# Seven quarter products for each pair of gate blocks, and the conditioning vectors made by column groups

**Profiler page.** How to read it: one execution, slowest core, us unless ns; L and a number is a source line. 1 busy time by engine, 2 the same in 40 slices (tenths; PEclk the granted TensorE clock), 3 DMA queues, 4 the chain that set the end, 5 groups by cost and what they waited for, 6 DMA issues and landing times.

```text
span 2100.0 us, 25029 instructions
## 1 busy us (share of the span) xinstructions
PE 2010.4 (96%) x9957; PEld 1348.4 (64%) x9957; DVE 964.4 (46%) x2068; ACT 486.3 (23%) x778; POOL 140.3 (7%) x198
## 2 busy tenths in 40 slices
PE   6999999999999998999889999999999999999995
PEld 3787776677767786333457877766677677853333
DVE  1136118667766776111172350286677316651116
ACT  1241103433420001111143411134334200101112
POOL 2000000000010003000030000000000000020001
PEclk8999999999999999999999999999999999989998
DMA  9691112324243515998671111124232422369994
GB/s 371 217 333 48 33 51 72 126 90 141 74 163 128 211 54 206 357 365 331 250 267 60 61 50 32 50 73 143 82 133 72 170 81 100 119 229 355 368 341 171
DMA packets 169509, 345.31 MB, mean 164 GB/s; under 512 B 10865, under 2 KB 124081, under 8 KB 159729
## 3 DMA queue, kind: packets, MB, share of 16 engines
q1 hardware_dynamic: 141712, 248.97, 33.5%
q0 software_dynamic: 21024, 72.00, 9.3%
q10 hardware_dynamic: 6656, 22.71, 2.7%
HBM read 286.17 MB, written 60.10 MB: 165 GB/s over the span
## 4 chain that ended last, share of the span: by engine, by line
PE 83%; DMA 8%; DVE 6%; ACT 1%; issue 1%; POOL 1%; SPq 0%; POOLq 0%; DVEq 0%; ACTq 0%
PE PS L1044 78%; DMA store<-in_expert_w_up_dram 4%; PE PS L1048 4%; DMA ar<-in_ada_w_dram 1%; DVE ar L1725 1%; DMA mg<-rows_h,idxi 1%; DMA xr<-out_y_dram 1%; DVE xr L549 1%; ACT store L1514 0%; POOL rows L1016 0%; DMA mg<-rows,posi 0%; DVE store L1725 0%; ACT ar L1514 0%; DMA store<-rows,posi 0%; PE PS L558 0%
## 5 line engine op out<-in xcount | busy, mean ns | idle before, releaser
L1044 PE MATMUL PS<-store 128*128 128x320 f32 (+2 forms) x4192 | 1102.0, 424 | 2.6 <-DVE ar L1725 1.7
L1044 PEld LDWEIGHTS PS<-store 128*128 128x128 f32 (+1 forms) x4192 | 780.7, 189 | 297.1 <-issue 19.1
L1044 PE MATMUL PS<-store,mg 128*64 (+2 forms) x2152 | 499.1, 536 | 22.1 <-DMA store<-in_expert_w_up_dram 12.3
L1044 PEld LDWEIGHTS PS<-store,mg 128*64 128x64 f32 (+1 forms) x2152 | 233.6, 155 | 236.7 <-issue 211.9
L549 DVE SCALAR_TENSOR_TENSOR xr<-store,cs,xr 128x256 f32<-128x256 f32 x560 | 246.7, 482 | 10.0
L1514 ACT ACTIVATE xr<-PS 128x256 f32<-128x256 f32 (+1 forms) x108 | 56.1, 525 | 554.8 <-PE PS L1044 554.8
L1514 ACT ACTIVATE ar<-PS 128x640 f32<-128x640 f32 (+4 forms) x131 | 86.8, 694 | 373.1 <-PE PS L1048 188.9
L1725 DVE TENSOR_TENSOR mg<-PS,mg 128x256 f32<-128x256 f32 x33 | 14.0, 425 | 317.4 <-ACT mg L1514 317.4
L1514 ACT ACT_TABLE_LOAD x112 | 143.7, 1283 | 2.0
L1725 DVE TENSOR_TENSOR ar<-PS,xr 128x640 f32<-128x640 f32 x32 | 26.4, 825 | 153.2 <-PE PS L1044 153.2
L1514 ACT ACTIVATE mg<-PS 128x256 f32<-128x256 f32 x66 | 25.4, 384 | 241.6 <-PE PS L1044 223.3
(11 more groups left out here) (249 smaller groups left out, 1408.1 us busy)
## 6 DMA issues: line engine op xcount, KB each, us to landing
store<-in_w_in_dram SPq DMA_DIRECT2D x50, 1024.0 KB, 7.3
store<-in_ada_w_dram SPq DMA_DIRECT2D x43, 1024.0 KB, 5.0
store<-in_expert_w_gate_dram SPq DMA_DIRECT2D x33, 1024.0 KB, 8.5
store<-in_expert_w_up_dram SPq DMA_DIRECT2D x33, 1024.0 KB, 10.8
store<-in_expert_w_down_dram SPq DMA_DIRECT2D x33, 1024.0 KB, 5.6
rows<-const POOLq DMA_DIRECT2D x2, 8960.0 KB, 36.4
rows<-ar ACTq DMA_DIRECT2D x33, 512.0 KB, 8.9
mg<-rows SPq DMA_DIRECT2D x27, 512.0 KB, 11.9
```

The lines of the kernel that those rows point to most:

```text
L1044: return nc.tensor.matmul(out, lhsT, rhs, start=start, stop=stop, skip_group_check=True)
```

**Starting point.**

- time, median of 3 runs: 2102.02 us (2101.32 to 2102.88)
- span of the profiled execution: 2100.0 us
- PE, matmuls: 2010.4 us busy, 96%
- PE, weight loads (beside the matmuls): 1348.4 us, 64%
- DVE: 964.4 us, 46%
- ACT: 486.3 us, 23%
- POOL: 140.3 us, 7%
- mean DMA rate: 164 GB/s
- the chain that ended last: PE 83%, DMA 8%, DVE 6%

**Computes.**

```python
D_MODEL, DEPTH, N_BRANCH, BRANCH_W = 1024, 2, 3, 512

# in each layer, for the 640 tokens (TOK; HALF is 320); two conditions: context and latent
mod = (silu(cond) @ ada_w + ada_b)[:, None, :]          # ada_w is 1024 x 6144
sh_a, sc_a, gt_a, sh_m, sc_m, gt_m = split(mod, 6)
h = x * (1 + sc_a) + sh_a
mg = (h @ w_in)[..., -3 * D_MODEL:]                     # the gate columns, 1024 x 3072
proj = einsum('blnc,ncd->blnd', stack([br_a, br_b, br_c], axis=2), w_branch)
gates = sigmoid(mg).reshape(B, L, 3, D_MODEL)
y = sum(gates * proj, axis=2) @ w_out
```

**Patch.** The gate blocks are made two at a time. The pair's 1024 x 256 weights are cut in quarters (4 slices of rows by 128 columns) and so are the 1024 x 640 tokens (4 slices by 320). Instead of eight quarter products of 4 matmuls there are seven, of sums and differences of the quarters. The tokens' sums are made once for each layer by VectorE; those of the weights by VectorE for each pair, in four operations 512 elements wide, one of them into a place of its own and three over the block. Partial results stay in PSUM while ScalarE copies them out, and VectorE adds the copies to others; the sigmoid then runs from SBUF. Steps are ordered anew, in pairs: the gates of a pair stand beside one pair of heads, its branch blocks beside a later one.

For the conditioning vectors VectorE's row sums are gone. A block is now 256 rows by 1024 columns; the two conditions stand in a padded 128 x 32 array for each slice of rows, and TensorE multiplies it with four stretches of 256 columns, each into its own group of 32 columns of the array (PSUM partitions), for two slices of rows: 8 matmuls for each block. The sums of four blocks add up in SBUF, and the next layer's two vectors are turned feature by feature by two transposes each. The ring has five places; the sixth holds sums. The head means stand at the pairs of heads 0 and 2 behind the gates, and so do the rotations.

```diff
-MOD_FIRST, MOD_ALL = 8, 24
-RING = 6
+VECTORS, MOD_PARTS = 6, 4
+RING = 5
+HOME_PARTS = 6
 ...
 def merge_step(m):
 
-    n, r = divmod(m, 8)
-    return r // 4, (1, 0, 2)[n], r % 4
-
-def gate_beside(u):
+    run, q = divmod(m, 4)
+    half, n = ((0, 1), (0, 0), (1, 1), (1, 0), (0, 2), (1, 2))[run]
+    return half, n, q
+
+def gates_beside(u):
 
     if u < 12:
-        return u
-    return 12 + (u - 12) // 2 if u % 2 == 0 else None
-
-def branch_beside(u):
-
-    if u < 12:
-        return u
-    return 12 + (u - 12) // 2 if u % 2 else None
+        return u if u % 2 == 0 else None
+    return {13: 12, 16: 14, 19: 16}.get(u)
+
+def branches_beside(u):
+
+    if u < 11:
+        return (u - 1, u) if u % 2 else ()
+    return {11: (10,), 12: (11,), 14: (12,), 15: (13,), 17: (14,), 18: (15,)}.get(u, ())
+
+MERGE_LATE = 16
+
+def next_pair(branches):
+
+    return next((m + 1 for m in branches if m % 2 and m + 1 < MERGE_STEPS), None)
 
 def heads_beside(u):
 
-    return {2: (0, 1), 5: (2, 3)}.get(u, ())
+    return {0: (0, 1), 2: (2, 3)}.get(u, ())
 
 ...
+        QUARTER = 4 * HALF
+
+        def quarter(ap):
+            return ap.rearrange("p (k t) -> p k t", k=4)
+
+        h11, h12, h21, h22 = (h3[:, 4 * i:4 * i + 4, HALF * j:HALF * (j + 1)] for i in range(2) for j in range(2))
+        ht4 = quarter(beside[:, 0:QUARTER])
+        ws1 = beside[:, QUARTER:QUARTER + 512].rearrange("p (k c) -> p k c", k=4)
+        ht12 = [[quarter(mg[:, QUARTER * (2 + i):QUARTER * (3 + i)]) for i in range(2)],
+                [quarter(xr[:, QUARTER * (2 + i):QUARTER * (3 + i)]) for i in range(2)]]
 ...
-                    return A["ada_w"][next_layer if name[1] < MOD_FIRST else l, :, 256 * name[1]:256 * (name[1] + 1)].rearrange("(k p) c -> p k c", p=P)
+                    rows = slice(256 * name[2], 256 * (name[2] + 1))
+                    return A["ada_w"][next_layer if name[1] < 2 else l, rows, D * name[1]:D * (name[1] + 1)].rearrange("(k p) c -> p k c", p=P)
 ...
-                def modulation(m, b):
-
-                    ps = on.wait_slot(pe, ("mod", b))
-                    pe.wait_ge(on.acc_ready, m + 1)
-                    if b < MOD_FIRST:
-                        last = column_sums(ps, acc[b % 2])
-                    else:
-                        for c in range(2):
-                            last = mm(ps[GROUP * c:GROUP * (c + 1), 0:256], cst("ones")[:, 0:GROUP], acc[b % 2][:, 256 * c:256 * (c + 1)], True, True)
+                def modulation(v, part):
+
+                    ps = on.wait_slot(pe, ("mod", v, part))
+                    w = view(on.wait_block(pe, ("ada", v, part)), 2)
+                    for k in range(2):
+                        for j in range(4):
+                            last = mm(ps[32 * j:32 * (j + 1), 0:256], cond_wide[:, 32 * (2 * part + k):32 * (2 * part + k + 1)],
+                                      w[:, k, 256 * j:256 * (j + 1)], k == 0, k == 1)
                     last.then_inc(on.filled, 1)
 
-                def gate(m):
+                def vector_turned(v):
+
+                    on.wait_moved(pe, ("mod", v, MOD_PARTS - 1))
+                    ps = on.wait_slot(pe, ("turn", v))
+                    for h in range(2):
+                        last = turn(ps[:, P * h:P * (h + 1)], mod_acc[v % 2][:, P * h:P * (h + 1)])
+                    last.then_inc(on.filled, 1)
+
+                def product(out, w, h, first, last_one):
+
+                    for k in range(4):
+                        last = mm(out, w[:, k, :], h[:, k, :], first and k == 0, last_one and k == 3)
+                    return last
+
+                def gates(m):
 
                     half, n, q = merge_step(m)
                     w = view(on.wait_block(pe, ("mg", half, n, q // 2)), KD)
-                    feature_major(("gate", half, n, q), w, h3, slice(P * (q % 2), P * (q % 2) + P))
+                    turn1, turn2 = ht12[m // 8 > 0]
+                    x = on.wait_slot(pe, ("gate", half, n, q))
+                    left, right = x[:, 0:HALF], x[:, 512:512 + HALF]
+                    product(left, w[:, 0:4, 0:P], h11, True, True).then_inc(on.product, 1)
+                    product(right, w[:, 4:8, 0:P], h21, True, True).then_inc(on.product, 1)
+                    y = on.wait_slot(pe, ("gate", half, n, q + 1))
+                    low, high = y[:, 0:HALF], y[:, 512:512 + HALF]
+                    pe.wait_ge(on.summed, weights_summed(m, 0))
+                    if m == 8:
+                        pe.wait_ge(on.kept, kept_count(4, 0))
+                    product(low, ws1, turn1, True, True).then_inc(on.product, 1)
+                    pe.wait_ge(on.summed, weights_summed(m, 1))
+                    pe.wait_ge(on.kept, kept_count(m, 1))
+                    product(left, w[:, 0:4, 0:P], turn2, False, True).then_inc(on.product, 1)
+                    product(high, w[:, 4:8, P:2 * P], ht4, True, True)
+                    pe.wait_ge(on.kept, kept_count(m, 3))
+                    product(left, w[:, 0:4, P:2 * P], h12, False, True).then_inc(on.filled, 1)
+                    product(low, w[:, 4:8, 0:P], h22, False, True).then_inc(on.filled, 1)
 ...
+                pe.wait_ge(on.cond_ready, 1)
                 for u in range(UNITS // 2):
                     if u == 4:
                         pe.wait_ge(on.rope_ready, 6)
                         on.wait_moved(pe, ("kcT",))
                     scores(u)
+                    if gates_beside(u) is not None:
+                        gates(gates_beside(u))
 ...
+                    for m in branches_beside(u):
+                        branch(m)
                     for head in heads_beside(u):
                         head_squares(head)
-                    if gate_beside(u) is not None:
-                        gate(gate_beside(u))
                     for c in rot_beside(u):
                         swapped(c)
 ...
+                def gate_parts(m):
+
+                    half, n, q = merge_step(m)
+                    pair = m // 2
+                    x, y = on.slot(("gate", half, n, q)), on.slot(("gate", half, n, q + 1))
+                    act.wait_ge(on.product, 4 * pair + 1)
+                    if m:
+                        on.wait_moved(act, ("proj",) + merge_step(m - 1))
+                    f(sig[0][:, 0:HALF], x[:, 0:HALF], ACT.Copy).then_inc(on.kept, 1)
+                    act.wait_ge(on.product, 4 * pair + 3)
+                    f(sig[1][:, HALF:TOK], y[:, 0:HALF], ACT.Copy).then_inc(on.kept, 1)
+                    act.wait_ge(on.product, 4 * pair + 4)
+                    f(sig[0][:, HALF:TOK], x[:, 0:HALF], ACT.Copy).then_inc(on.kept, 1)
+
+                def gates_opened(m):
+
+                    half, n, q = merge_step(m)
+                    x = on.wait_filled(act, ("gate", half, n, q))
+                    f(sig[1][:, 0:HALF], x[:, 0:HALF], ACT.Copy).then_inc(on.gate_ready, 1)
+                    act.wait_ge(on.gate_ready, 5 * (m // 2) + 3)
+                    for i in range(2):
+                        f(sig[i], sig[i], ACT.Sigmoid).then_inc(on.gate_ready, 1)
 ...
+                        if (p, t) == (PAIRS - 1, T - 1):
+                            turn1, turn2 = ht12[0]
+                            tt(turn1, h12, h11, ALU.subtract).then_inc(on.summed, 1)
+                            dve.wait_ge(on.summed, 1)
+                            tt(turn2, h22, turn1, ALU.subtract).then_inc(on.summed, 1)
+                            dve.wait_ge(on.summed, 2)
+                            tt(ht4, h21, turn2, ALU.subtract).then_inc(on.summed, 1)
+
+                def weights_summed_first(m):
+
+                    half, n, q = merge_step(m)
+                    w = on.wait_block(dve, ("mg", half, n, q // 2)).rearrange("p (k c) -> p k c", k=KD)
+                    if m:
+                        on.wait_filled(dve, ("gate",) + merge_step(m - 1))
+                    tt(ws1, w[:, 0:4, P:2 * P], w[:, 4:8, P:2 * P], ALU.add)
+                    tt(w[:, 0:4, P:2 * P], w[:, 0:4, 0:P], w[:, 0:4, P:2 * P], ALU.subtract).then_inc(on.summed, 1)
+
+                def weights_summed_second(m):
+
+                    half, n, q = merge_step(m)
+                    w = on.ring_slot(("mg", half, n, q // 2)).rearrange("p (k c) -> p k c", k=KD)
+                    dve.wait_ge(on.summed, weights_summed(m, 0))
+                    dve.wait_ge(on.product, 4 * (m // 2) + 1)
+                    step(tt(w[:, 0:4, 0:P], ws1, w[:, 0:4, 0:P], ALU.subtract))
+
+                def weights_summed_last(m):
+
+                    half, n, q = merge_step(m)
+                    w = on.ring_slot(("mg", half, n, q // 2)).rearrange("p (k c) -> p k c", k=KD)
+                    dve.wait_ge(on.product, 4 * (m // 2) + 2)
+                    tt(w[:, 4:8, 0:P], w[:, 4:8, 0:P], w[:, 0:4, 0:P], ALU.subtract).then_inc(on.summed, 1)
+
+                def gate_parts_added(m, part):
+
+                    half, n, q = merge_step(m)
+                    pair = m // 2
```

(196 more changed lines are left out.)

101 lines of the change are left out of this document (50 added, 51 removed).

**Outcome.** The edit cost 1.6% of the run time.

The changed kernel takes 2139.06 us (median of 4 runs, 2136.54 to 2140.25), the kernel before 2102.45 us (4 runs). The ratio is 1.0165, with a 95% interval of 1.0152 to 1.0178: about 35 us slower, where 2067 us were forecast.

What follows compares the result with a forecast made beforehand. The prediction took TensorE to bound the kernel where the change acts; 2102 - 53 (gate matmuls) + 16 (conditioning blocks) + 3 (new waits) = 2068 us. It predicted 2067 us, range 2055 to 2084.

Steps and rivals of the forecast that it cites:

- from group to group with hardly a gap: In the merge TensorE was said to run its matmul groups nearly without gaps while VectorE and ScalarE wait for it.
- the term for new waits: Waits for weight sums, copies out of PSUM and, at the start of the pairs of heads, padded conditions: 3 us in all.
- The chance of 0.04 for a slower kernel: Strongest way: column groups not overlapping, 3.5 us a conditioning block, 116 us more, about 2165 us; chance of slower 0.04.
- The saving: Gate blocks in both layers' merges: each of 24 pairs loses 4 matmuls of 0.55 us, 52.7 us, all on the path.
- The conditioning blocks: Matmuls for 40 conditioning blocks, about 1.0 us each, 40 us against 24 us for the old ones: +16 us.
- lost its row sums as expected: VectorE loses row sums of 6.38 us a block, gains some 5 us a pair, and stays off the path.

Runs made afterwards that it cites:

- the order undone: The changed kernel with rotations and head means moved ahead of the gate and branch blocks beside pairs of heads 0, 1 and 2: 2090.02 us, ratio 0.9935.

**Why the prediction was wrong.**

**The main cause is where the head means and the rotations stand.** In the changed kernel they follow the gates of pairs 0 and 2 with no branch block beside them. With these two moved ahead of the gates, and nothing else altered, the ratio to the kernel before fell from 1.0165 to 0.9935: about 48 us, of the 72 us between the forecast 2067 and the measured 2139. The change with that order is about 14 us faster than the kernel before, not 35 us slower.

**What the order does.** The prediction said that TensorE goes from group to group with hardly a gap, so that only its own work counts. That was true of the kernel before because each of the first twelve pairs of heads had 13 us of gate and branch matmuls to put beside the soft maximum, the head means and the rotations. With the head means behind the gates there is a chain on ScalarE and VectorE of 13.2 us (330.41 to 343.56 in the trace): two sigmoids, two table loads, logarithms, exponentials, gating, rotations. TensorE starts the next pair's scores only at its end. TensorE has under 5 us of work beside it, and no branch block. From the first pair to the fourth it stood idle 21.2 us in this way, in the first layer alone; with both moved ahead 2.65 us were left. With only the rotations ahead of the gates 22 us of the whole loss came back, with only the head means ahead 32 us.

**The clock made it dearer.** Around these waits the granted clock fell to its lower level, 1.2 GHz. In three windows of the changed kernel (stretch, its length, busy time and instructions of PE, PEld, DVE, ACT and POOL, then the granted clock, DMA share and GB/s):

```profile
338.00:348.00 10.00, 4.89 (x12) 3.24 (x13) 9.33 (x22) 2.54 (x8) 0.00 (x0) 0.50 0.01 2
361.00:369.00 8.00, 6.21 (x16) 4.12 (x17) 3.03 (x11) 1.32 (x5) 0.00 (x0) 0.57 0.24 85
389.00:403.00 14.00, 7.79 (x19) 4.92 (x20) 9.52 (x23) 2.59 (x7) 0.00 (x0) 0.52 0.00 0
```

Sixteen records of 320 columns, 4.57 us at 2.4 GHz, took 6.36, 6.98 and 7.38 us there, 7.0 us more in all in one layer. Over the first four pairs of heads the mean granted clock was 0.84; with the head means and the rotations ahead of the gates it was 0.98. The Trainium skill, "TensorE: Matmul & The Clock Gate" (Part 1), says that the throttled clock is the default state and that activity lifts it; the trace agrees, in that the clock was 1.00 in the same stretch before, fell only where idle time came in, and was back at 1.00 from 348 to 351 us, once the matmuls had resumed.

**The step that failed** is the term for new waits, which the prediction put "at 3 us in all", because a product of 2.2 us covers a sum or a copy. For the gates' own sums and copies that held: a pair of gates, 56 records in 15.27 us, has no gap, and the rest of each merge gained 14.2 and 16.5 us. But the move of the head means and the rotations was in the diff and was given no term; the prediction did not ask what TensorE has left to do while ScalarE and VectorE are busy with them. In its place stand about 22 us a layer of new idle time in the first pairs of heads and ahead of them (21.2 and 2.40, less 1.5 of before), and 7.0 us a layer of matmuls at the lower clock. The chance of 0.04 for a slower kernel was put on the wrong event, matmuls in column groups that run one after the other, at 2165 us. They ran side by side, in 1.01 us a block.

**The saving was sized nearly right.** The sum had 52.7 us for one quarter product less in each of 24 pairs of gates. In the kernel with the head means and the rotations ahead, making one product of each pair twice cost about 50 us (ratio to the kernel before 1.0171 for 0.9935), and 27.2 us in the first layer's merge, for 26.3 worked out.

**The conditioning blocks were sized somewhat low.** The sum had 1.0 us for each of 40 blocks, less the 24 us of the old ones: 16 us in all. A block takes 1.01 us from start to start, and the branch block between two of them 4.50 us for 16 records (436.08 to 440.58), 0.13 us above the rate of the 48 records before (13.12 us from 434.04 to 447.16). With both, the estimate is 40 x 1.14 - 24, or some 22 us.

**What is left of the miss.** With the head means and the rotations ahead the kernel takes about 2089 us, 22 us above 2067. The traces name these parts. A wait of 2.40 us in each layer ahead of the first scores, for VectorE's token sums and the padded conditions behind them; the four records of 512 columns behind it took 3.63 us in layer 1, and such four take 1.88 to 1.95 us elsewhere. In each layer 2.65 us of short waits in the first pairs of heads, where the kernel before has 1.5. The 6 us of the conditioning blocks. And a wait at the first output tile of layer 1, 3.56 us in the changed kernel and 3.69 with the order undone, which the kernel before passes with 0.83: VectorE stood 3.70 us for the token rows to come back into SBUF. In the changed kernel:

```profile
732.93 0.88 POOL L1021 DMA_DIRECT2D xr<-out_y_dram  x1 [87.14 <-DVE ar L1810]
...
748.99 0.43 DVE L1810 TENSOR_TENSOR ar<-PS,ar 128x256 f32<-128x256 f32 x1 [3.70 <-DMA xr<-out_y_dram]
...
749.56 0.41 PE L1073 MATMUL PS<-const,ar 128*128 128x128 f32 x2 [3.56 <-DVE ar L1810]
```

That transfer took 16.0 us here, against 13.7 us at most before (issued at 716.43, used at 730.12). Why it was longer was not tried. These parts add up to some 18 to 20 us, of which the sum had 3. The stretch from layer 2's output product to the end is longer by 3.94 us (351.99 for 348.05); TensorE's waits for expert weights there are 7.3 us for 4.5. What lengthens them is open, and so is the small rest.

**VectorE** lost its row sums as expected: 818.0 us busy for 964.4. No run tests what that bought by itself. VectorE was busy 46% of the span before and was not the bound; what mattered was a few us of it at one place of the order.

**What to carry to other kernels.**

A diff that moves small work needs a term for each move: follow the chain of the engines that take its result, and ask how much work the bounding engine has beside it at that very place. Long work (here 15 us of gates) belonged behind the start of a chain of short steps, not ahead of it. And an idle hole on TensorE can cost more than its length: here the matmuls behind it ran at the lower clock, 7.0 us a layer on top of 21.2 us of idle time.

**What the runs showed of the hardware that was not expected.**

- Waits as short as 1.85 us were followed by slow matmuls. With only the head means ahead of the gates TensorE was busy without a gap from 327 to 336 us, idle for 1.85 us, and then 16 records of 320 columns took 6.26 us for 4.57, at a granted clock of 0.56 from 339 to 341 us. With the head means and the rotations ahead, four records of 512 columns took 3.63 us instead of 1.88 to 1.95 behind the idle time of 2.40 us. The length of a wait alone does not decide it: in the changed kernel the same 2.40 us, in both layers, were followed by 16 records in 4.57 and 4.58 us, at full clock.
- Four column groups of float32 matmuls overlapped nearly fourfold, about 3.5 times: 16 records of 256 columns in 1.01 us. At the rate of the 320-column records (0.274 us each, so 0.219 for 256 columns) one after the other they would take 3.5 us. The Trainium skill, "TensorEngine Tiling (Array Packing)" (Key Properties), says that tiles work independently and that a change of the tiling mode drains the engine. The first part agrees with the 1.01 us; the 0.13 us more of a branch block between two such groups may be the second, but no run here separates it.
